# Keeping the last expert step's rows on chip and splitting the pair sums between engines

**Profiler page.** One profiled execution on the slowest core, in us unless ns is written; L12 is line 12 of the kernel. 1 busy time (PEld: TensorE's weight loads), 2 busy tenths in 40 slices (PEclk: granted clock), 3 DMA queues, 4 the chain that ended last, 5 costly groups with the idle time before them and its releaser, 6 DMA issues. The chain is left out here.

```text
span 1212.8 us, 14783 instructions
## 1 busy us (share of the span) xinstructions
PE 1082.0 (89%) x5798; PEld 707.8 (58%) x5798; DVE 529.3 (44%) x1055; ACT 245.8 (20%) x670; POOL 149.9 (12%) x298
## 2 busy tenths in 40 slices
PE   4899998999999999999989999999946998978846
PEld 2344777777777887889567777754422333322312
DVE  2102604567797485476645555443353111111105
ACT  2100000276632122464110010101110110100001
POOL 2000500011414000023010000000001111210001
PEclk9899999999999999899989999999967999999877
DMA  9967642053323434124361423359275999999954
GB/s 360 290 223 192 204 75 72 1 121 93 71 70 70 105 62 87 37 71 132 113 234 70 70 91 118 95 151 315 87 303 207 417 419 416 418 420 419 409 182 177
DMA packets 93088, 226.31 MB, mean 187 GB/s; under 512 B 21279, under 2 KB 39952, under 8 KB 78783
## 3 DMA queue, kind: packets, MB, share of 16 engines
q1 hardware_dynamic: 83270, 202.70, 51.1%
q10 hardware_dynamic: 4624, 12.75, 3.0%
q0 software_dynamic: 5120, 9.88, 2.3%
HBM read 210.60 MB, written 23.08 MB: 193 GB/s over the span
## 5 line engine op out<-in xcount | busy, mean ns | idle before, releaser
L2335 PE MATMUL ps<-w_gate_up,xT 128*64 128x512 f32 x528 | 133.0, 644 | 24.0 <-DMA w_gate_up<-w_e_up 22.5
L555 PE MATMUL ps<-hT,w_ring 128*128 128x288 f32 x576 | 145.7, 414 | 5.5 <-PEq L106 3.6
L555 PEld LDWEIGHTS ps<-hT,w_ring 128*128 128x128 f32 x576 | 110.5, 194 | 36.6 <-issue 6.5
L2335 PEld LDWEIGHTS ps<-w_gate_up,xT 128*64 128x64 f32 x528 | 41.7, 148 | 113.0 <-issue 82.5
L2481 DVE TENSOR_TENSOR act<-silu_gate,ps 128x256 f32<-128x256 f32 x17 | 7.2, 421 | 202.8 <-ACT silu_gate L2296 202.8
L2353 PE MATMUL ps<-w_down,actT 128*64 128x512 f32 x264 | 62.1, 598 | 8.8 <-DVE actT L2485 8.8
L1204 PE MATMUL ps<-hT,w_ring 128*128 128x288 f32 x264 | 67.7, 406 | 0.0
L1489 DVE SCALAR_TENSOR_TENSOR conv_y<-z_staged,convT,conv_y 128x600 f32<-128x600 f32 x72 | 59.7, 843 | 8.4 <-ACT conv_y L943 6.6
L405 PE MATMUL ps<-w_ring,hT 128*128 128x512 f32 x128 | 59.0, 621 | 4.1 <-DMA w_ring<-w_in 4.1
L1204 PEld LDWEIGHTS ps<-hT,w_ring 128*128 128x128 f32 x264 | 49.3, 190 | 13.2 <-issue 0.5
L405 PEld LDWEIGHTS ps<-w_ring,hT 128*128 128x128 f32 x128 | 25.1, 199 | 35.5 <-issue 31.0
(11 more groups left out here) (495 smaller groups left out, 1853.9 us busy)
## 6 DMA issues: line engine op xcount, KB each, us to landing
w_ring<-w_in SPq DMA_DIRECT2D x16, 2048.0 KB, 13.9
w_gate_up<-w_e_gate SPq DMA_DIRECT2D x32, 1024.0 KB
w_gate_up<-w_e_up SPq DMA_DIRECT2D x32, 1024.0 KB
w_down<-w_e_down SPq DMA_DIRECT2D x32, 1024.0 KB, 25.8
w_ada_slots<-w_ada SPq DMA_DIRECT2D x10, 2048.0 KB, 9.2
w_ring<-w_ada SPq DMA_DIRECT2D x2, 2048.0 KB, 12.3
w_ring<-w_pa SPq DMA_DIRECT2D x2, 2048.0 KB, 8.6
w_ring<-w_pb SPq DMA_DIRECT2D x2, 2048.0 KB, 8.0
```

Of the source, the lines that this page charges most:

```text
L555: last = nc.tensor.matmul(psum[:, bank + hf, 0:HALF], w[:, c, 128 * q:128 * q + 128], x[:, c, HALF * hf:HALF * hf + HALF], start=c == 0, s ...
L2335: last = te.matmul(psum[side(u), s % 2, :], xT[:, s % 2, c, side(u)], gu[s % GU_BUFS][:, u, :, c, :], start=c == 0, stop=c == KC - 1)
```

**Old kernel.**

| what | value |
|---|---|
| time, median of 3 runs | 1214.78 us (1213.45 to 1216.45) |
| the profiled execution's own time, and its span | 1214.94 us, 1212.8 us |
| granted TensorE clock, mean | 0.95 |
| busy share PE, DVE, ACT, POOL | 89%, 44%, 20%, 12% |
| last step's gate/up matmuls start, after their weights | 1157.00 us |
| indirect scatters of expert rows | 17, each about 1.0 us of GpSimd's queue |
| loads of pair rows, first and last issue | 1176.8 and 1178.9 us |

**Reference program.**

```python
combine = one_hot(gsel)[..., :, None] * exp_w[..., None, :]      # two nonzero weights for each token
for gi in range(N_GROUPS):
    a = jnp.einsum('btd,edf->btef', h, w_e_gate[gi])
    u = jnp.einsum('btd,edf->btef', h, w_e_up[gi])
    act = jax.nn.silu(a) * u * combine[..., gi, :, None]
    out = out + jnp.einsum('btef,efd->btd', act, w_e_down[gi])
x = x + g2 * out                                                 # g2: one row for the prompt, one for each sequence
y = rmsnorm(x, final_norm)
```

**Modification.** The routing also keeps, on chip, a matrix rows_of that holds for every slot of the last step (step 16) the weight with which its row goes into every token. It is built by ten VectorE operations (slot_rows) and ten TensorE matmuls against the identity, ahead of the first gate product. The DRAM rows that step 16 would have written are zeroed early by one indirect DMA. Step 16's result is copied to y_last in SBUF and isn't scattered, so the reload waits for the scatters of steps 0 to 15 and for the zeroing. In the final stage tiles 0 and 1 (EARLY) are summed by ScalarE (first row times its weight) and VectorE (second row times its weight, added; times g2; added to x), and a TensorE product of rows_of with the gated y_last is added from PSUM. Tiles 2 to 4 keep the diagonal matmuls and add the product of rows_of with y_last in the same PSUM accumulation. The tiles of pair rows and several other buffers move to other addresses.

```diff
...
 LONE_AT = 8
 FIXED = NE // 2 + 1
 STEPS = (NE + OVER_BLOCKS) // 2
+LAST = FIXED - 1
 GU_BUFS, WD_BUFS = 3, 4
 BIG = 1e30
 ROUTE_CONST = 64
...
             weights("w_gate_up2", base)]
     m.wd = [rows("w_down0", base + 32768), rows("w_down1", ring), rows("w_down2", base + 103616), rows("w_down3", base + 87232)]
     m.kept_rows = base
-    m.y_base = ring
+    m.y_base, m.gu_base = ring, ring + 51200
     tail = Region(nc, base + 96448)
     m.iota, m.rc, m.rcb = tail("iota", [128, 128]), tail("route_const", [128, ROUTE_CONST]), tail("route_const_bf", [128, 280], BF16)
     m.x2 = Region(nc, base + 99520)("x2", [128, NT, D])
...
     sb = Region(nc, m.merge_base + 49152)
     ac = sb("act", [128, 2, DE])
     sb = Region(nc, m.merge_base + 51200)
     xg = sb("x_gathered", [128, 2, D])
     xT, aT = sb("xT", [128, 2, KC, 128]), sb("actT", [128, 2, 2, 128])
     routing = Region(nc, sb.offset)
+    m.y_last = Region(nc, m.spare[1])("y_last", [128, D])
+    slot_rows = Region(nc, sb.offset)("slot_rows", [128, 2 * NT, 128])
     yo = sb("y_block", [128, 2, D])
     sg = Region(nc, m.spare[0])("silu_gate", [128, 2, DE])
     em = routing("em", [128, NT, NE])
...
     low, high = m.rcb[:, 256:266], m.rcb[:, 266:276]
     gu, wd = m.gu, m.wd
     m.fin_ss = sb("fin_ss", [128, NT])
+    m.rows_of, iota, wl = sb("rows_of", [128, TOK]), sb("iota_kept", [128, 128]), sb("weight_last", [128, 2 * NT])
+    assert sb.offset <= m.merge_base + 87232
+    zeroed, lwd, lmd, lkd = sem("last_rows_zeroed"), sem("slot_rows_done"), sem("rows_of_mm"), sem("rows_of_kept")
+    even = lambda s: s // 2 + 1 - int(s >= LAST)
     gth, sct = ([sem(f"{n}{i}") for i in range(2)] for n in ("gathered", "scattered"))
     xtr, xev, gmm, sgd, acd, atr, aev, dmm, yev = (sem(n) for n in (
         "moe_xtr", "moe_xev", "moe_gu", "moe_silu", "moe_act", "moe_atr", "moe_aev", "moe_down", "moe_yev"))
+    m.yev = yev
     side = lambda u: slice(CAP * u, CAP * u + CAP)
-    def all_steps(eng, run):
+    def all_steps(eng, run, after=lambda hi: None):
         run(0, FIXED)
         eng.wait_ge(overd, 1)
         n = eng.value_load(m.over[0:1, OVER_BLOCKS:OVER_BLOCKS + 1], min_val=0, max_val=OVER_BLOCKS)
         with eng.If(n > 0):
             run(FIXED, STEPS)
+            after(STEPS)
             eng.nop()
         with eng.Else():
+            after(FIXED)
             eng.nop()
     def sync(sp):
...
         pool.wait_ge(h2tr, NT)
         pool.wait_ge(h2st[0], 48)
         pool.wait_ge(h2st[1], 32)
+        pool.wait_ge(ld, NT)
         p.memset(xg[:, :, :], 0.0).then_inc(ps, 1)
-        pool.wait_ge(ps, 1)
+        p.memset(m.y_last[:, :], 0.0).then_inc(ps, 1)
+        pool.wait_ge(ps, 2)
         last_tok, last_pair = p.to_reg(TOK - 1), p.to_reg(2 * TOK - 1)
         def gather(s):
...
             pool.wait_ge(tabd, 4)
             gather(lo)
             gather(lo + 1)
+            if lo == 0:
+                c = block_pair(LAST)
+                p.indirect_dma_start(out=m.y_dram[:, :], out_offset=bass.IndirectOffsetOnAxis(ap=m.pairs[:, c:c + 1], axis=0),
+                                     in_=m.y_last[:, :], in_offset=None,
+                                     bounds_check=last_pair, oob_is_err=False).then_inc(zeroed, 16)
             for s in range(lo, hi):
                 if s + 2 < hi:
                     gather(s + 2)
-                scatter(s)
-            for i in range(2):
-                pool.wait_ge(sct[i], 16 * ((hi + 1 - i) // 2))
-        all_steps(pool, run)
+                if s != LAST:
+                    scatter(s)
+        def scattered(hi):
+            pool.wait_ge(zeroed, 16)
+            pool.wait_ge(sct[0], 16 * even(hi - 1))
+            pool.wait_ge(sct[1], 16 * (hi // 2))
+        all_steps(pool, run, scattered)
         p.memset(m.fin_ss[:, :], 1.0).then_inc(m.all_scattered, 1)
     def scalar(act):
...
         act.wait_ge(wx, 2)
         a.activation(gx[:, :, :], gx[:, :, :], ACT.Exp).then_inc(ax, 1)
         a.activation(m.w[:, :, 1], m.w[:, :, 1], ACT.Exp).then_inc(ax, 1)
+        act.wait_ge(lmd, 1)
+        a.copy(m.rows_of[:, 0:SEQ], psum[:, 4, :])
+        a.copy(m.rows_of[:, SEQ:TOK], psum[:, 5, 0:TOK - SEQ]).then_inc(lkd, 1)
         def run(lo, hi):
             for s in range(lo, hi):
...
                     act.wait_ge(acd, s - 1)
                 a.activation(sg[:, s % 2, :], psum[:, s % 2, 0:DE], ACT.Silu).then_inc(sgd, 1)
                 act.wait_ge(dmm, s + 1)
+                if s == LAST:
+                    act.wait_ge(zeroed, 16)
+                    a.copy(m.y_last[:, :].rearrange("p (a d) -> p a d", a=2), psum[:, 4:6, :]).then_inc(yev, 1)
+                    continue
                 if s >= 2:
-                    act.wait_ge(sct[s % 2], 16 * (s // 2))
+                    act.wait_ge(sct[s % 2], 16 * (s // 2 if s % 2 else even(s - 2)))
                 a.copy(yo[:, s % 2, :].rearrange("p (a d) -> p a d", a=2), psum[:, 4:6, :]).then_inc(yev, 1)
         all_steps(act, run)
...
         def down(s):
             pe.wait_ge(aev, s + 1)
             pe.wait_ge(m.wd_loaded[s % WD_BUFS], 32 * (s // WD_BUFS + 1))
-            if s >= 1:
-                pe.wait_ge(yev, s)
+            pe.wait_ge(*((yev, s) if s else (lkd, 1)))
             for hf in range(2):
                 for c in range(2):
                     for u in range(1 if s == LONE_AT else 2):
...
                                          start=c == 0, stop=c == 1)
             last.then_inc(dmm, 1)
+        def rows_of_last():
+            pe.wait_ge(lwd, 2)
+            for t in range(NT):
+                r = ROWS[t]
+                for k in range(2):
+                    last = te.matmul(psum[:, 4 + t // 4, 128 * (t % 4):128 * (t % 4) + r], slot_rows[0:r, NT * k + t, :], m.ident[0:r, 0:r],
+                                     start=k == 0, stop=k == 1)
+            last.then_inc(lmd, 1)
         def run(lo, hi):
             x_transposes(lo)
+            if lo == 0:
+                rows_of_last()
             for s in range(lo, hi):
                 gate_up(s)
                 if s + 1 < hi:
...
         step(v.memset(z[:, 0:1], 0.0))
         tt(pr[:, :, :], one2, m.iota[:, 0:32].unsqueeze(1).broadcast_to([128, 2 * NT, NE]), ALU.mult)
         step(v.tensor_reduce(e_[:, :], pr[:, :, :], AX.X, ALU.add))
+        v.tensor_copy(iota[:, :], m.iota[:, :]).then_inc(lwd, 1)
         dve.wait_ge(pc, 1)
         v.tensor_scalar(iu32[:, :], psum[:, 0, 160:192], -1.0, 0.0, ALU.add, ALU.max).then_inc(ready, 1)
         tt(prk, onek, psum[:, 0, 0:160].unsqueeze(1).broadcast_to([128, 2, 160]), ALU.mult)
...
         tt(mx[:, :], mx[:, :], gsum[:, :], ALU.mult)
         step(v.reciprocal(m.w[:, :, 0], mx[:, :]))
         tt(m.w[:, :, 1], m.w[:, :, 1], m.w[:, :, 0], ALU.mult)
+        step(v.scalar_tensor_tensor(wl[:, :].rearrange("p (k t) -> p k t", k=2), step_[:, :].rearrange("p (k t) -> p k t", k=2),
+                                    float(block_pair(LAST)), m.w[:, :, :].rearrange("p t k -> p k t"), ALU.is_equal, ALU.mult))
+        for i in range(2 * NT):
+            last = v.tensor_scalar(slot_rows[:, i, :], iota[:, :], slot[:, i:i + 1], wl[:, i:i + 1], ALU.is_equal, ALU.mult)
+        last.then_inc(lwd, 1)
         def x_evacuate(s):
             dve.wait_ge(xtr, s + 1)
...
 def final_programs(nc, m, ins, outs, psum, sem):
     sb = Region(nc, m.kept_rows)
     x2 = sb("x2_again", [128, NT, D])
     gp, gn, fn = sb("g2_prompt", [128, D]), sb("g2_new", [64, D]), sb("final_norm_b", [128, D])
-    sb = Region(nc, m.y_base)
-    y = sb("y_pairs", [128, NT, 2, D])
+    y = [Region(nc, m.gu_base + 8192 * t if t < 4 else m.y_base)(f"y_pairs{t}", [128, 2, D]) for t in range(NT)]
+    sb = Region(nc, m.merge_base + 103616)
     diag = sb("diag_weight", [128, NT, 2, 128])
     yg = sb("y_gated", [128, 2, D])
-    sq = sb("fin_sq", [128, D])
+    sb = Region(nc, m.merge_base + 87232)
+    sq, y_last_g = sb("fin_sq", [128, D]), sb("y_last_gated", [128, D])
+    EARLY = 2
     ss, rs = m.fin_ss, sb("fin_rs", [128, NT])
     g2ld, x2ld = sem("g2_loaded"), sem("x2_reloaded")
     yl = [sem(f"y_loaded{t}") for t in range(NT)]
     dg, ysum, gated, x3, fq, fr, fo = (sem(n) for n in (
         "diag_done", "y_summed", "y_gated_done", "x3_done", "f_sq", "f_rs", "f_out"))
+    yw, ye, lg = sem("first_row_weighted"), sem("early_sums"), sem("y_last_gated_done")
     x = lambda t: x2[0:ROWS[t], t, :]
-    out = lambda t: y[0:ROWS[t], t, 0, :]
+    out = lambda t: y[t][0:ROWS[t], 0, :]
+    banks = lambda t: slice(2 * (0, 1, 3, 2, 0)[t], 2 * (0, 1, 3, 2, 0)[t] + 2)
     def sync(sp):
         for t in range(NT):
...
         sp.wait_ge(m.all_scattered, 1)
         for t in range(NT):
             r = ROWS[t]
-            sp.dma_start(y[0:r, t], m.y_dram[256 * t:256 * t + 2 * r, :].rearrange("(p k) d -> p k d", k=2)).then_inc(yl[t], 16)
```

(52 more changed lines are left out.)

**After the run.** Run time stayed within half a per cent, down by 0.45%.

| | before | changed |
|---|---|---|
| median | 1214.92 us | 1209.91 us |
| lowest to highest | 1213.45 to 1216.45 us | 1208.42 to 1212.25 us |
| span of the profiled execution | 1212.8 us | 1208.4 us |

The ratio of the changed kernel to the one before is 0.9955, with a 95% interval of 0.9943 to 0.9967: 5.0 us faster, where 7.5 us was forecast.

What follows compares the result with a forecast made beforehand. The tail was taken as latency-bound, with VectorE's chain then setting the end: 9.0 us gained, less 0.3 for TensorE and 1.2 at the experts' start, gives 7.5 us, so 1207.3 us, range 1203.8 to 1211.2.

Steps and rivals of the forecast that it cites:

- The round trip: Tail: step 16's scatter and reload go; reload hangs on step 15's scatter, ending at 1164, or 1173 if doubled.
- VectorE's chain of operations over the five tiles: Final stage: VectorE starts at about 1174.3 and takes 24.9 us, to 1199.2, which is 9.0 us earlier.
- TensorE's records: Final sums: 44 records instead of 40, at 0.50 us 22.2 us, 1173.4 to 1195.6, holding up tile 4 some 2 us.
- 0.3 us: Final sums: charge for TensorE holding up tile 4; no hold-up if the clock stays high after a short pause.
- When TensorE starts: Final sums: TensorE's 44 records run from 1173.4; the copy of step 16 ends at 1172.1.
- The start of the experts: Ahead of the first gate product: TensorE's 20 new records take 2.5 to 4 us; 1.2 us charged, passed on whole.

**Why the prediction was right in its direction and 2.5 us too large in its size.**

**The main cause.** The change made the kernel 5.0 us faster (ratio 0.9955) because two things came together. The last expert step's result no longer goes out to DRAM and back, so that the reload of the pair rows is issued 9.5 us earlier (at 1167.35 instead of 1176.83), and two of the five tiles are summed off TensorE, which makes room for the earlier start. Each was run by itself. With the rows kept on chip and all sums left on TensorE (60 matmul records instead of 40) the kernel took 1217.02 us (ratio 1.001, interval 0.9994 to 1.0025): no gain. With the split of the sums alone it took 1213.05 us (0.9975, interval 0.996 to 0.999). Both together: 0.9955. From the start of the last expert step's copy to the issue of the last store (the tail) the first took 1.35 us more than the kernel before, the second 2.5 us less, and both together 5.5 us less. The parts don't add up, since one part's gain is spent at the next limit until the other part moves that.

**The round trip (right).** It was forecast that step 15's scatter and the reload would be done about when the last step's copy ends, though other transfers still run. The scatter was issued at 1158.91 and the reload at 1167.35; the first pair tile was used at 1173.25, straight behind the copy.

**What would then set the end (wrong, and the main miss).** The forecast let VectorE's chain of operations over the five tiles, 24.9 us, set the end, and worked out TensorE's records beside it: 44 at 0.50 us, 22.2 us, which "would hold up tile 4 by some 2 us". It then charged 0.3 us for them, on the hope that the clock would stay high over a short pause. It doesn't: TensorE's last product ends at 1172.18, the next matmul starts at 1175.58, and the granted clock is 0.50 (1.2 GHz) over its first 5.8 us, 1.00 after. The eight records of tiles 0 and 1 took 6.63 us. With three matmuls that nobody reads added behind the last product they took 3.67 us, at a granted clock of 1.00, and the kernel took 1206.56 us (0.992 of the time before, against 0.9955): the clock is worth about 3 us. The 22.4 us that the records took is nearly what the forecast had computed; the decision to leave them out of the sum was wrong. It was wrong at the full clock too: with the three matmuls added VectorE still waited 1.76 us for TensorE ahead of tile 4. The forecast also left out VectorE's multiplication of the last step's rows with g2, 1.23 us, which did no harm, as it ran at 1173.38 ahead of the chain. By the Trainium skill, "TensorE: Matmul & The Clock Gate", section "What's actually happening", the array is throttled by default and activity releases the throttle; these two traces agree, as the matmuls that keep the engine active are enough to hold 1.00.

**When TensorE starts (1.1 us missed).** The records were put at 1173.4, right behind the copy, 2.3 us after the copy's start at 1171.13. They started at 1175.58, 3.35 us after the copy's start at 1172.23, although their input was ready at 1174.61. The pause isn't that of the input: between the end of the last product and the next matmul that waits for something lie 3.40 us in the changed kernel (1172.18 to 1175.58), 3.40 us with the three matmuls in between (1171.47 to 1174.87), and in the run with all sums on TensorE the data had landed 3.28 us before the first matmul (1172.25 to 1175.53). At this place in the program every engine goes through the branch on the overflow count. VectorE pauses 1.09 us there (1168.47 to 1169.57), and ScalarE shows no pause at all (its copy ends at 1173.24, its next operation starts at 1173.25). The kernel before has the same branch, under a wait of 10.79 us for the reload, where such a pause would not show. The Trainium skill, "Runtime: NRT & Kernel Launch", section "Instruction fetch mechanics", states that a taken branch whose target isn't in the current window forces a fetch of its page before the engine goes on; the traces show a pause at that place of a constant size, and two instruction transfers inside it (at 1173.0 to 1173.2 in the changed kernel), which fits. The trace doesn't say for which engine they are, and no run here moved the branch, so the cause is argued and not shown.

**The start of the experts (charged, and given back by the clock).** 1.2 us was charged, to be paid whole at the end. Counted from the router's last logits (896.24 before, 897.38 now), the first gate product ends 0.51 us later (931.96, 933.61). TensorE's 20 records cost nothing net, since the clock rose under them: the gate product behind them fell from 9.85 to 7.09 us. What is paid is on VectorE: 0.12 us for a copy, and 0.71 us in which one operation waited (below), less 0.32 us behind them. At the start of the last step's gate product it is 1.35 us (1157.00, 1159.49), close to the charge; why it grew on the way is open. But that gate product then takes 7.09 us instead of 8.47, so that the last copy starts 274.85 us after the logits, where it was 274.89 us before: nothing is paid. The forecast had no such term. It isn't chance of one execution: the last gate product took 7.09 us in the three traced kernels with the 20 records, and 8.47 and 8.48 us in the two without them. With the matmuls that make rows_of done three times over, 5.2 us more ahead of the first gate product, it took 8.78 us, and the kernel took 1216.13 us, 6.2 us more than the changed one.

**The sum.** The tail was forecast to shrink by 8.7 us and shrank by 5.5 (37.16 to 31.65 us from the copy to the last store's issue): 2.0 us of the miss is TensorE's queue not charged (records that end at 1195.6 put the end of VectorE's work 5.9 us later, at 1201.5, as 1197.97 did with 1203.86; the forecast had 1199.5), 1.1 us its late start and 0.2 us its longer records. With the clock held up by the three added matmuls the tail was 28.68 us, near the forecast's 28.5, with the late start in it: of the 3.2 us missed nearly all could be had back by the clock alone. The experts' charge of 1.2 us was not paid, so the terms as the traces have them give 7.5 - 3.2 + 1.2 = 5.5 us. Measured were 5.0 us, with an interval of 4.0 to 6.9 us; the two profiled executions differ by 4.4 us in their spans, because 1.14 us was lost ahead of anything that was changed. That 7.5 us came out within 2.5 us is in part luck: a term that was left out and one that was not paid stood against each other.

**What to carry to other kernels.**

When a wait is taken out, list every queue behind it with its own start, its count of instructions and its clock, and let the longest set the end; a term that the arithmetic gives ("2 us late") goes into the sum, unless a row shows that it doesn't apply. A gain of latency and a relief of the engine behind it can each be worth little alone (here nothing and 2.5 us) and be worth 5 us together, so a first half that measures "no change" isn't a verdict on the whole. And where TensorE pauses ahead of the last serial stage and the granted clock falls in that pause, a few matmuls that nobody reads can be worth more than they cost: here 3 us for three of them.

**What the runs showed of the hardware.**

- A pause of TensorE can cost nearly as much again behind it, and its length alone doesn't tell whether it will. In the changed kernel step 16's gate product came after 1.91 us of idleness and took 7.09 us for its 32 records, all at full rate; in the kernel before it came after 4.12 us and took 8.47 us. After the 3.40 us behind the last product the next eight records took 6.63 us instead of the 3.43 us that eight take at full rate. But in the kernel before, the gate product of step 10 came after 2.00 us of idleness and took 8.78 us, and that of step 13 came after 2.39 us and took 7.09 us.
- VectorE can be held up by a memory fill of GpSimd. In the changed kernel GpSimd's fill starts later, since it now waits for the last logits, and one small operation of VectorE meets it. The timeline of the changed kernel:

```profile
897.72 1.80 POOL L2269 MEMSET x_gathered<- 128x2048 f32 x1 [6.70 <-DVE logits L2119]
898.45 0.18 DVE L2419 TENSOR_TENSOR gone<-gone,mx 128x20 f32<-128x20 f32 x1
898.66 0.89 DVE L2430 TENSOR_SCALAR pen<-gone 128x20 f32<-128x20 f32 x1
899.58 0.33 DVE L2419 TENSOR_TENSOR em<-logits,pen 128x160 f32<-128x160 f32 x1
```

  The scalar operation on 20 columns takes 0.89 us and ends with the fill (897.72 + 1.80 = 899.52); the same one took 0.18 us before, while the operations with two tensors beside the fill keep their 0.18 us. The other three traced kernels with this order of fill and logits show the same 0.89 us. The Trainium skill, "SBUF — State Buffer", section "Who interferes with whom", says that GpSimd and a VectorE operation in a two-port mode can't run at once, that the later one blocks fully, and that scalar operations can enter such a mode when their operands meet its conditions; this trace agrees.
